# Tap weights made earlier on VectorE, conv output without splits between results, and the conv norm's shift one tile later

### What is the reference?

```python
def conv_module(x, w_in, b_in, dw_w, dw_b, ln_g, ln_b, w_out, b_out):
    C = w_out.shape[0]
    h = x @ w_in + b_in
    h = h[..., :C] * jax.nn.sigmoid(h[..., C:])
    h = lax.conv_general_dilated(h, dw_w[:, None, :], window_strides=(1,),
                                 padding=[(CONV_WIDTH - 1, 0)],
                                 dimension_numbers=('NWC', 'WIO', 'NWC'),
                                 feature_group_count=C) + dw_b
    h = jax.nn.silu(layer_norm(h, ln_g, ln_b))
    return h @ w_out + b_out

def swiglu(x, w_gate, w_up, w_down):
    return (jax.nn.silu(x @ w_gate) * (x @ w_up)) @ w_down

# every sub-layer: x <- LayerNorm(ALPHA * x + sublayer(x)); D = 1024, FFN 2816, CONV_WIDTH 31
```

### Which lines change?

Three parts. First, the six tap-weight instructions of channel tiles 0 to 2 no longer stand together at the head of the convolution in VectorE's list: tile 0's stand behind the first result of the output projection of layer 0, tile 1's ahead of the first result of the first FFN's down projection, and tile 2's behind it. Second, in the conv output TensorE makes all eight products before the norm's shares, VectorE and ScalarE take the splits of the last conv output tile at the first result, VectorE makes no split between the later results and one ahead of the norm, and the rest follows behind the norm. Third, the conv norm's shift is made at the third channel tile and no longer at the second, each share and square one tile later, and the filler behind the last tile is 8 matmuls where it was 32.

```diff
--- before.py
+++ after.py
@@ -804,14 +804,19 @@
             if first:
                 linear(*((name, m) for m in range(first)))
                 norm_shift(e)
+            if first == AT_ONCE:
+                for m in range(first, KT):
+                    linear((name, m))
+                for k in range(KT - 2):
+                    norm_share(e, k)
+                    stay_busy(7, BUSY)
+                first = KT
             for m in range(first, KT):
                 linear((name, m))
                 if m == 1:
                     norm_shift(e)
                 for k in range(0 if m <= max(first, 2) else m - 2, m - 1):
                     norm_share(e, k)
-                    if m == first == AT_ONCE:
-                        stay_busy(7, BUSY)
             norm_share(e, KT - 2)
             norm_squares(e)

@@ -835,13 +840,14 @@
                     if c + 3 < KT:
                         linear(("conv_gate", c + 3))
                         linear(("conv_value", c + 3))
-                    if c == 1:
+                    if c == 2:
                         norm_shift(2)
                     taps(c)
-                    if c >= 2:
-                        norm_share(2, c - 2)
+                    if c >= 3:
+                        norm_share(2, c - 3)
+                norm_share(2, KT - 3)
                 norm_share(2, KT - 2)
-                stay_busy(7, 4 * BUSY)
+                stay_busy(7, BUSY)
                 norm_squares(2)
                 outputs("conv_out", 3, first=AT_ONCE)
             steps = [(f"{n}{layer}", f) for f in range(FT) for n in ("gate", "up")]
@@ -1162,7 +1168,7 @@

         def outputs(name):
             for m in range(KT):
-                upto(linear_ahead[STEP[name, m]], act)
+                upto(after((name, KT - 1)) if name == "conv_out" and m == 0 else linear_ahead[STEP[name, m]], act)
                 if m:
                     norm_square(NORM_OF[name], m - 1)
             norm_square(NORM_OF[name], KT - 1)
@@ -1174,7 +1180,7 @@
                 for c in range(KT):
                     lo_copy(("conv_gate", c))
                     lo_copy(("conv_value", c))
-                    if c == 4:
+                    if c == 5:
                         norm_shifted(2)
                     upto(conv_ahead(c, 3) - 1, act)
                     act.wait_ge(sum_done, STEP["conv_gate", c] + 1)
@@ -1190,9 +1196,9 @@
                     for g in range(LAGS):
                         act.wait_ge(glu_ok, LAGS * c + g + 1)
                         nc.scalar.copy(rep[lag_rows(g, 1), c, g, 1:REP_W], rep[lag_rows(g, 0), c, g, 0:REP_W - 1]).then_inc(rep_ok, 1)
-                    if c >= 4:
-                        norm_square(2, c - 4)
-                for k in range(KT - 4, KT):
+                    if c >= 5:
+                        norm_square(2, c - 5)
+                for k in range(KT - 5, KT):
                     norm_square(2, k)
                 norm(2)
                 outputs("conv_out")
@@ -1472,10 +1478,25 @@
             if e < 4:
                 upto(after(BEHIND[e], AT_ONCE - 1 + LATE_SLOTS), dve)

+        def tap_weights(c, g):
+
+            if c == g == 0:
+                dve.wait_ge(tap_cols_ok, 2 * LAGS + 2)
+                dve.wait_ge(band_ok, LAGS)
+            if c >= TAP_SLOTS:
+                dve.wait_ge(taps_full, c - TAP_SLOTS + 1)
+            shape = [P, TAP_STEPS, BAND]
+            nc.vector.tensor_tensor(tap_w[:, c % TAP_SLOTS, g], tap_cols[:, c, g].unsqueeze(2).broadcast_to(shape),
+                                    band[:].unsqueeze(1).broadcast_to(shape), ALU.mult).then_inc(tap_w_ok, 1)
+
         def outputs(name):
             t, e = tokens(name), NORM_OF[name]
             for m in range(KT):
-                upto(linear_ahead[STEP[name, m]], dve)
+                if name != "conv_out":
+                    upto(linear_ahead[STEP[name, m]], dve)
+                if name == "down0" and m == 0:
+                    for g in range(LAGS):
+                        tap_weights(1, g)
                 s, x = STEP[name, m], res[:, m, 0:t]
                 other, got = ps[:, lin_bank[name, m], t:2 * t], ps[:, lin_bank[name, m], 0:t]
                 dve.wait_ge(lin_full, s + 1)
@@ -1490,6 +1511,11 @@
                 else:
                     ins = nc.vector.tensor_tensor(x, x, got, ALU.add)
                 ins.then_inc(sum_done, 1)
+                if m == 0 and name == "conv_out":
+                    upto(after(("conv_out", KT - 1)), dve)
+                if m == 0 and name in ("w_out", "down0"):
+                    for g in range(LAGS):
+                        tap_weights(0 if name == "w_out" else 2, g)
                 if m == 0:
                     norm_first(e)
                 if m + 1 < KT:
@@ -1498,18 +1524,9 @@
                                                    op0=ALU.mult, op1=ALU.subtract).then_inc(ln_pre, 1)
                 if m >= 3:
                     square_sum(e, m - 2)
+            if name == "conv_out":
+                upto(after(("gate1", 0)), dve)
             norm(e)
-
-        def tap_weights(c, g):
-
-            if c == g == 0:
-                dve.wait_ge(tap_cols_ok, 2 * LAGS + 2)
-                dve.wait_ge(band_ok, LAGS)
-            if c >= TAP_SLOTS:
-                dve.wait_ge(taps_full, c - TAP_SLOTS + 1)
-            shape = [P, TAP_STEPS, BAND]
-            nc.vector.tensor_tensor(tap_w[:, c % TAP_SLOTS, g], tap_cols[:, c, g].unsqueeze(2).broadcast_to(shape),
-                                    band[:].unsqueeze(1).broadcast_to(shape), ALU.mult).then_inc(tap_w_ok, 1)

         def convolved(c):

@@ -1539,9 +1556,6 @@
                                                        op0=ALU.add, op1=ALU.mult).then_inc(glu_ok, 1)
                 for g in range(LAGS):
                     nc.vector.memset(rep[lag_rows(g, 1), :, g, 0:1], 0.0)
-                for c in range(3):
-                    for g in range(LAGS):
-                        tap_weights(c, g)
                 for c in range(KT):
                     sums(c)
                     upto(conv_ahead(c, 3) - 1, dve)
@@ -1552,12 +1566,15 @@
                     if 2 <= c < KT - 1:
                         for g in range(LAGS):
                             tap_weights(c + 1, g)
-                    if c >= 5:
-                        square_sum(2, c - 4)
+                    if c >= 6:
+                        square_sum(2, c - 5)
                 for c in range(KT - 3, KT):
                     convolved(c)
-                    if c < KT - 1:
-                        square_sum(2, c - 1)
+                    if c == KT - 3:
+                        square_sum(2, 3)
+                    if c == KT - 2:
+                        square_sum(2, 4)
+                        square_sum(2, 5)
                 norm(2)
                 outputs("conv_out")
             t = NORM_T[3 * layer + 1]
```

### What does the profiler show before the change?

How to read it: one execution, slowest core, us unless ns; L and a number is a source line. 1 busy time by engine, 2 the same in 40 slices (tenths; PEclk the granted TensorE clock), 3 DMA queues, 4 the chain that set the end, 5 groups by cost and what they waited for, 6 DMA issues and landing times.

```text
span 587.8 us, 12035 instructions; the slowest of 8 cores (578.8 to 587.8 us)
## 1 busy us (share of the span) xinstructions
PE 536.2 (91%) x4674; PEld 473.2 (81%) x4674; DVE 441.9 (75%) x797; ACT 367.9 (63%) x690; POOL 80.4 (14%) x127
## 2 busy tenths in 40 slices
PE   5899999979999979999989976899988799996994
PEld 4557897866767869999989976899988799996893
DVE  2753413687897687999987989986257789998695
ACT  3453414577887657888758574754265678877763
POOL 5200000341000001333310010000010112432000
PEclk8899999989999989999999997788887788899898
DMA  7880456778121493999986963643203379999651
GB/s 213 236 287 1 144 108 150 164 150 219 38 72 37 130 327 127 288 317 310 303 288 202 323 221 108 194 163 112 72 2 106 110 215 310 327 329 323 221 178 36
DMA packets 39844, 109.64 MB, mean 187 GB/s; under 512 B 3667, under 2 KB 14803, under 8 KB 39619
## 3 DMA queue, kind: packets, MB, share of 16 engines
q1 hardware_dynamic: 39040, 106.41, 59.4%
q0 software_dynamic: 640, 2.09, 1.5%
q10 hardware_dynamic: 108, 0.38, 0.2%
HBM read 108.26 MB, written 0.60 MB: 185 GB/s over the span
## 4 chain that ended last, share of the span: by engine, by line
PE 45%; DVE 29%; issue 13%; ACT 9%; DMA 3%; POOL 1%; POOLq 0%; SPq 0%; ACTq 0%; DVEq 0%
DVE w_lo L399 13%; PE ps L630 10%; PE ps L831 5%; PE ps L538 5%; PE ps L637 4%; PE ps L564 4%; ACT w_hi L390 3%; PE ps L744 3%; PE ps L730 3%; DVE h_f L1589 2%; PE ps L546 2%; DVE late_lo L399 2%; DVE sum_f L1578 2%; PE ps L570 2%; DMA w_raw<-in_x_t 2%
## 5 line engine op out<-in xcount | busy, mean ns | idle before, releaser
L399 DVE TENSOR_TENSOR w_lo<-w_raw,w_hi 128x1024 bf16<-128x1024 f32 x81 | 98.7, 1233 | 18.4 <-ACT w_hi L390 18.1
L390 ACT CAST w_hi<-w_raw 128x1024 fp32r<-128x1024 f32 (+1 forms) x85 | 86.5, 1034 | 17.9 <-PE ps L637 10.2
L399 DVE TENSOR_TENSOR w_lo<-late_raw,w_hi 128x1024 bf16<-128x1024 f32 x75 | 93.5, 1253 | 4.2 <-ACT w_hi L390 3.9
L630 PE MATMUL ps<-act_r,w_hi 128*128 128x320 f32 (+1 forms) x480 | 88.7, 327 | 7.2 <-DVE sum_f L1294 4.9
L630 PEld LDWEIGHTS ps<-act_r,w_hi 128*128 128x128 f32 (+1 forms) x480 | 74.1, 196 | 8.7 <-DVE sum_f L1294 5.1
L390 ACT CAST w_hi<-late_raw 128x1024 fp32r<-128x1024 f32 x75 | 77.4, 1040 | 3.8 <-PE ps L637 3.7
L630 PE MATMUL ps<-act_r_m,w_hi 128*128 128x256 f32 x352 | 57.9, 311 | 1.6 <-DVE act_r_m L1454 1.6
L630 PE MATMUL ps<-h_r,w_hi 128*128 128x320 f32 (+1 forms) x304 | 47.3, 307 | 6.7 <-ACT w_hi L390 6.7
L630 PEld LDWEIGHTS ps<-act_r_m,w_hi 128*128 128x128 f32 x352 | 50.7, 216 | 1.9 <-issue 1.9
L630 PEld LDWEIGHTS ps<-h_r,w_hi 128*128 128x128 f32 x304 | 42.9, 195 | 7.8 <-ACT w_hi L390 7.5
L1612 POOL TENSOR_TENSOR h_r<-h_f,h_r 128x320 fp32r<-128x320 f32 (+1 forms) x20 | 35.4, 1768 | 100.2 <-ACT h_r L1217 100.2
(11 more groups left out here) (244 smaller groups left out, 1031.4 us busy)
## 6 DMA issues: line engine op xcount, KB each, us to landing
w_raw<-in_weights SPq DMA_DIRECT2D x94, 512.0 KB, 5.8
late_raw<-in_weights SPq DMA_DIRECT2D x88, 512.0 KB, 6.3
w_raw<-in_x_t SPq DMA_DIRECT2D x8, 512.0 KB, 5.1
nbias<-bias_scratch SPq DMA_DIRECT2D x6, 512.0 KB, 12.2
w<-in_w SPq DMA_DIRECT2D x1, 1024.0 KB, 10.2
nbias_late<-bias_scratch SPq DMA_DIRECT2D x2, 512.0 KB, 17.4
nbias<-bias_scratch SPq DMA_DIRECT2D x8, 112.0 KB, 9.7
res<-in_x_own POOLq DMA_DIRECT2D x1, 640.0 KB, 8.0
```

The lines of the kernel that those rows point to most:

```text
L390: nc.scalar.copy(out, raw).then_inc(hi_done, 1)
L399: e.tensor_tensor(lo_part(c, 0, c.cols), raw, hi_part(c, 0, c.cols), ALU.subtract).then_inc(c.lo[0], 1)
L630: nc.tensor.matmul(ps[0:m, b, 0:2 * t], hi_part(c, o_, o_ + m), x(k)[0], start=(k == 0), stop=False)
```

### How fast was the old version?

| | |
|---|---|
| time, median of 3 | 596.0 us (588.51 to 596.41) |
| the profiled execution, its own time | 589.52 us |
| its span on the slowest core (core 4) | 587.8 us |
| spans of all cores | 578.8 to 587.8 us |
| busy on core 4: TensorE, VectorE, ScalarE, GpSimd | 536.2, 441.9, 367.9, 80.4 us |
| chain that ended last: TensorE, VectorE, issue, ScalarE, DMA | 45%, 29%, 13%, 9%, 3% |
| granted clock, median of die 0 and of die 1 | 0.962, 0.937 |

### Faster or slower?

The kernel now needs 3.2% less time.

The changed kernel took 583.04 us (median of 8, 567.34 to 590.75) against 593.77 us before (median of 10, 585.23 to 603.97). These medians lie 10.7 us apart (1.8%). The ratio of the two kernels is 0.9682, with a 95% interval from 0.9602 to 0.9763, that is 3.2% faster or about 19 us; it is formed from fast executions alone, those in which neither die ran over 1% longer than the other at a lower clock (of the changed kernel the two of 569.59 and 567.34 us). The forecast was 9 us.

What follows compares the result with a forecast made beforehand. It took VectorE to bound the convolution's entry, and VectorE, TensorE and transfers the FFN behind it. Entry 7 + filler 1 + conv output 1.5 - overrun 0.5 = 9 us, 596 to 587 us, range 579 to 593.

Steps and rivals of the forecast that it cites:

- the conv output: Conv output: taking some five splits of 1.22 us off the chain brings the norm about 5 us forward; 1.5 us kept.
- the filler: Filler matmuls at the conv norm: from 32 to 8, 2.10 to 0.5 us, less one more share; 1 us gained.
- the first wait: Convolution entry: TensorE idle 4.90 us behind six tap-weight tiles, next 16 matmuls 2.5 us slower; 4.9 and about 2 gained.
- the wait at the conv norm's shift: Convolution entry: another 1.7 us before the conv norm's shift, taken off the path by moving the tap-weight tiles.
- the discount: Convolution entry: of 8.5 us gained only 7 kept, because VectorE and ScalarE stay close behind TensorE there.
- The 1.69 us: Profile reading at the convolution entry: time that passes before the conv norm's shift, counted as 1.7 us of gain.
- 4.8 us for three transfers: FFN behind the convolution: three moved splits free their raw buffers later, costing three transfers, about 4.8 us.
- The overrun of the moved tap weights: Down projection and output projection: tap-weight tiles moved into VectorE's waits there overrun them by some 0.5 us in all.
- The forecast's strongest way to a slower kernel: FFN's later transfers and splits give back more than the conv output gained, lower convolution clock: 599 us; slower by over 2% 0.03.

### Why was the prediction wrong?

The direction was right and the size was not: about 9 us (1.5%) were forecast, and the ratio of 0.968 is 3.2%, some 19 us. On core 3, whose clock was not held down, 17.9 us can be placed. The medians over all executions, 10.7 us apart, look closer to the forecast, but that is luck: on a core whose stages can be followed the terms are not what it made them.

**The main cause of the gain** is the entry of the convolution, 14.9 of 17.9 us on that core. TensorE stood still there twice in the kernel before: 5.67 us until VectorE's first sum, because six tap-weight instructions (6.9 us from the first start to the last end) stood ahead of it, and 3.99 us until the first convolved tile, from which the norm's shift is taken. Behind each wait its matmuls ran slow. The stretch from TensorE's low-part products ahead of the first wait to its filler matmuls inside the conv norm, called the stretch below, fell from 70.8 to 55.8 us. In the order of the list: the first wait with its slow matmuls was worth 7.7 us, the wait at the shift with its slow matmuls 5.9 (what is left of the 13.6 us by which the filler behind the last tile came sooner, counted from the start of the stretch), the shorter filler 1.3. With the tap weights moved alone the stretch was 6.2 to 7.6 us shorter on the cores of die 0, with the shift moved alone 6.3 to 6.7 us on three of them, and with both and the shorter filler, the conv output put back to what it was, 55.8 us were left of 70.8 to 72.1.

**The step that failed: the wait at the conv norm's shift was put at 1.7 us, and the moved tap weights were to take it away.** It was worth 5.9 us, and moving the shift one tile later is what took it away; the forecast gave that part of the change no price. With the tap weights moved alone the wait did not go but grew to 5.48 us, and with the shift moved alone it was gone. Of the 8.9 us between the forecast and core 3, this wait makes up 4.2, the discount below 1.5, the conv output 1.5, and small terms the rest. Three things were missed about the wait.

- The 1.69 us was read on core 4, whose clock was granted at 0.81 through the convolution (below). On a slower TensorE a wait that VectorE ends is shorter, because TensorE arrives later: on the six cores that were not held at 0.81 the same wait was 2.99 to 4.17 us. From the end of the first wait to the end of the second passed 16.94 us on core 4 and 16.96 us on core 3, the pace of VectorE, while TensorE's own work in between took 15.25 and 12.97 us. The row was true of that core and wrong as the price of the wait for the others. The page shows the slowest core, and here that was the disturbed one.
- No slow matmuls were counted behind it, though they were counted behind the first wait. There were 1.7 us of them on core 3 (5.38 against 3.72 us for 64 tap matmuls) and 2.6 on core 0 (6.32).
- The two waits were added as if one move removed both. VectorE worked almost without a gap from its last split ahead of the first wait to the first convolved tile (1.2 us idle in 24, for ScalarE), so its list set the end of the second wait. With the tap weights moved alone that tile came 6.2 us sooner while TensorE was there 7.7 us sooner, which is why the wait grew.

**The discount was wrong as well.** The 8.5 us of both waits and the slow matmuls were cut to 7 in the belief that VectorE and ScalarE would stay close behind TensorE. They did not limit it: the stretch was 55.8 us on every core at full clock, with TensorE busy for 55.1 us of it on core 3 and VectorE for 44.6.

**The first wait was right in kind and near in size**: 4.9 us and about 2 us of slow matmuls were forecast, and 7.7 in all were found on core 3 (5.87 and 1.83). That the slow matmuls come from the idle time is shown: with filler matmuls in both waits of the kernel before, and nothing else changed, the granted clock behind them was 1.00 where it had been 0.65 and 0.70, eight products took 1.44 us where they had taken 2.50, and the 64 tap matmuls 3.72 where they had taken 5.38. Window of the kernel before behind the first wait, on core 3, and the one behind the second (the last three numbers are granted clock, transfers' share, GB/s):

```profile
367.33:373.00 5.67, 5.67 (x34) 5.24 (x36) 4.39 (x9) 5.50 (x12) 0.00 (x0) 0.65 0.28 83
...
384.30:390.00 5.70, 5.70 (x66) 5.42 (x66) 5.64 (x8) 3.65 (x7) 0.00 (x0) 0.70 0.58 149
```

and with the fillers, the same core and instructions:

```profile
365.90:371.50 5.60, 5.60 (x66) 5.25 (x68) 4.32 (x9) 5.43 (x12) 0.00 (x0) 1.00 0.28 78
...
383.20:389.00 5.80, 5.80 (x84) 5.45 (x83) 5.74 (x10) 3.80 (x8) 0.00 (x0) 1.00 0.59 157
```

A mean of 0.65 or 0.70 lies between the two levels, 1.2 GHz (0.5) and 2.4 GHz. Cut finer, the piece behind the first wait shows both, on core 3:

```profile
368.50:370.00 1.50, 1.50 (x8) 1.30 (x8) 1.41 (x3) 1.45 (x5) 0.00 (x0) 0.50 0.00 0
...
371.50:373.00 1.50, 1.50 (x16) 1.27 (x17) 1.47 (x3) 1.45 (x3) 0.00 (x0) 1.00 0.79 287
```

The Trainium skill, "TensorE: Matmul & The Clock Gate", section "Part 1: The HAM clock gate", says the same: TensorE's clock is halved once it has been idle and comes back only under work; the rows above agree, and so does the run with fillers. The same section says that dense matmuls on three or more cores of a die take the whole die to 13/16 of the clock, 0.81. The level agrees with this trace and the reach does not: cores 4 and 5 of the kernel before had 0.81 over most of the convolution, while cores 6 and 7 of the same die had 0.93 and 0.97 in the same window, and on die 0, where the same kernel ran on all four cores, 64 tap matmuls away from the waits took 3.71 us where core 4's took 4.43. No run here shows what set it. The window of core 4:

```profile
382.30:428.00 45.70, 45.70 (x558) 42.71 (x558) 26.49 (x45) 18.69 (x40) 0.00 (x0) 0.81 0.35 109
```

In the changed kernel core 4 had 0.81 too, but ahead of the convolution:

```profile
250.00:300.00 50.00, 50.00 (x393) 47.44 (x392) 43.93 (x52) 34.67 (x58) 13.63 (x13) 0.81 0.88 275
```

So it came to the convolution at 370.56 us and not at 355.87, and its span fell by 7.2 us only, from 587.8 to 580.6, though its stretch fell from 76.5 to 58.2 us. Whether the change has a part in when and how often cores are held at 0.81 stays open.

**The conv output was right in kind.** About 5 us gained and 3.5 given back were forecast, 1.5 in all; 6.4 and 3.4 were measured, 3.0 in all, and with this part put back alone the time from the conv norm to the first sum of the second FFN went from 37.8 us back to 40.8 (to 40.1 on core 3). What gives it back is VectorE alone. Ahead of that first sum it made three splits before the change and six after it. Kernel before, core 3:

```profile
466.31 1.21 DVE L399 TENSOR_TENSOR w_lo<-late_raw,w_hi 128x1024 bf16<-128x1024 f32 x1
467.45 2.35 DVE L399 TENSOR_TENSOR w_lo<-w_raw,w_hi 128x1024 bf16<-128x1024 f32 x2
```

and the changed kernel, core 3:

```profile
445.01 1.21 DVE L399 TENSOR_TENSOR late_lo<-late_raw,late_hi 128x1024 bf16<-128x1024 f32 x1
446.15 3.48 DVE L399 TENSOR_TENSOR w_lo<-late_raw,w_hi 128x1024 bf16<-128x1024 f32 x3
449.55 2.35 DVE L399 TENSOR_TENSOR w_lo<-w_raw,w_hi 128x1024 bf16<-128x1024 f32 x2
```

From 466.31 to the sum at 469.72 are 3.41 us, from 445.01 to 451.82 they are 6.81: three times 1.14. The forecast's other price, 4.8 us for three transfers, was none: with the gate and up loads of that FFN cut by half the transfers' share fell from 1.00 to 0.67, the stage stayed at 74.5 us and the time ahead of it at 37.8.

**Two small terms.** The filler was put at 1 us and gave 1.3 (1.95 to 0.61 us). The overrun of the moved tap weights was put at 0.5 us and was 0.13: the four in the down projection, 2.35 us for each two, fit into waits of 2.63 and 3.11 us, and the two in the output projection into one of 2.05, all but this rest. The forecast's strongest way to a slower kernel, an FFN that gives back more than the conv output won and a lower clock in the convolution, did not come about; the mean clock over the convolution rose from 0.91 to 0.93 on die 0 to 1.00.

### What carries over to other kernels?

Take the length of a wait from a core whose clock is undisturbed: on a core with a slower TensorE, a wait that another engine ends looks shorter than it is. Price two waits on the same engine's list together, by the time at which that engine delivers, and count the slow matmuls behind each of them. Give each part of a change a price of its own, also one that only moves a step in an order: the shift one tile later took 6.3 to 6.7 us off by itself. Work moved out of a chain is gained only as far as the next stage has room on that engine; a stage where it has no gap returns it instruction by instruction, and a full transfer share beside it proves nothing until the loads are made smaller.

### What was not expected of the hardware?

The length of the slow stretch behind a wait is not a constant: with a wait of 5.48 us the 64 tap matmuls behind it took 4.93 us on core 0 and 6.26 on core 2 of the same run, against 3.71 at full clock. Such pieces spread the time of the convolution in the kernel before from 70.8 to 72.1 us over the cores of die 0, while every kernel without such a piece, and the one with fillers, has the same length on these cores within 0.04 us.
